# Retention and gate projection emitted in turns, QK norm emitted one head ahead, and the conv diagonals built by GpSimd and ScalarE

### Which function is being tuned?

```python
def even_mixer(h, w_in, gn_g, conv_w, conv_b, ln_g, ln_b, w_out):
    q, k, v, g, u = jnp.split(h @ w_in, [512, 1024, 2048, 3072], axis=-1)
    o = retention_chunkwise(rotary(q), rotary(k) * 128 ** -0.5, v)   # chunks of 128
    o = jax.nn.silu(g) * head_groupnorm(o, gn_g)
    a, gate = jnp.split(u, 2, axis=-1)
    y = depthwise_causal_conv(a * jax.nn.sigmoid(gate), conv_w) + conv_b   # width 31
    c = jax.nn.silu(layernorm(y, ln_g, ln_b))
    return jnp.concatenate([o, c], axis=-1) @ w_out

def odd_mixer(h, w_qkv, qn_g, kn_g, w_o):
    q, k, v = jnp.split(h @ w_qkv, 3, axis=-1)
    q, k = rmsnorm(per_head(q), qn_g), rmsnorm(per_head(k), kn_g)
    return stick_breaking(q, k, v) @ w_o

for layer in range(2):
    h = h + mixer[layer](rmsnorm(h, norm_mix_g[layer]))
    n = rmsnorm(h, norm_mlp_g[layer])
    h = h + jnp.square(jax.nn.relu(n @ w1[layer])) @ w2[layer]
```

### What was edited?

Three parts of the first phase change. Retention and the gate projection become two Python generators, whose steps are recorded in turns: one channel group of the gate projection, then one of the three parts of a retention chunk. The diagonal blocks of the convolution get two buffers; 16 of the 31 blocks are made by GpSimd in one instruction and 15 by ScalarE in one instruction each, in place of one VectorE instruction for all. In the QK norm the projection and the square of head pair n+1 are recorded before the rest of head pair n, and banks go round all seven.

```diff
@@ -356,8 +356,11 @@
             mmctr = [0]
             hnctr = [0]
 
+            mm_set = [[0, 1, 2]]
+
             def mm_bank():
-                i = mmctr[0] % 3
+                st = mm_set[0]
+                i = st[mmctr[0] % len(st)]
                 mmctr[0] += 1
                 return pp[:, i, :], b_pp[i]
 
@@ -464,8 +467,8 @@
                 b_ocT = [Buf(f"ocT{i}") for i in range(16)]
                 hdn = sb(es0, "hdn", [128, 8, 30 + TN], BF16)
                 b_hdn = [Buf(f"hdn{i}") for i in range(8)]
...
                 b_hdn = [Buf(f"hdn{i}") for i in range(8)]
-                dg = sb(es0, "dg", [128, 31, 128], BF16)
-                b_dg = Buf()
+                dg2 = [sb(es0, f"dg{i}", [128, 31, 128], BF16) for i in range(2)]
+                b_dg2 = [[Buf(), Buf()], [Buf(), Buf()]]
...
+                    def ret_gen():
+                        for c in range(TCH):
+                            i2 = c % 2
...
+                            K.op(dve, lambda e, i2=i2, bank=bank, mb=mb: e.tensor_tensor(
+                                out=scT[i2][:], in0=bank.rearrange("p (h t) -> p h t", h=4), in1=mb, op=ALU.mult),
+                                reads=[bb, b_c], writes=[b_scT[i2]])
+                            yield
...
+                            K.op(aux, lambda e, c=c: e.tensor_tensor(out=og[:], in0=tmpn[:], in1=sgb[:, c, :], op=ALU.mult),
+                                 reads=[b_tmpn, b_sg], writes=[b_og])
+                            yield
+
+                            def tro(e):
...
+                            K.op(act, lambda e, c=c: e.activation(out=ocT[:, 0:8, c * 128:(c + 1) * 128],
+                                                                   in_=tp[:].rearrange("p (k t) -> p k t", k=8), func=AF.Copy),
+                                 reads=[b_tp], writes=b_ocT[0:8])
+
+                            yield
...
+                    def ag_gen():
+                        for j in range(2):
+                            wa, bwa = load_w(s_win, 0, 3072 + j * 512)
+                            wg, bwg = load_w(s_win, 0, 4096 + j * 512)
+                            for cc in range(4):
+                                ch = j * 4 + cc
+                                banka, bba = mm_bank()
+                                bankg, bbg = mm_bank()
+
...
+                                K.op(dve, lambda e, i2=i2, ch=ch, bank=banka: e.tensor_tensor(
+                                    out=hdn[:, ch, 30:30 + TN], in0=bank[:, 0:TN], in1=sig[i2][:], op=ALU.mult),
+                                    reads=[bba, b_sig[i2]], writes=[b_hdn[ch]])
+                                yield
+                    _rg, _ag = ret_gen(), ag_gen()
+                    _dr = _da = False
+                    while not (_dr and _da):
+                        if not _da:
+                            try:
+                                next(_ag)
+                            except StopIteration:
+                                _da = True
+                        if not _dr:
+                            try:
+                                next(_rg)
+                            except StopIteration:
+                                _dr = True
                     sum_ps = pp[:, 3, 0:TN]
                     sq_ps = pp[:, 4, 0:TN]
                     for ch in range(8):
                         cwv = convw[:].rearrange("p (w c) -> p w c", c=8)[:, :, ch]
-                        K.op(aux, lambda e, cwv=cwv: e.tensor_tensor(
-                            out=dg[:], in0=ident.unsqueeze(1).broadcast_to([128, 31, 128]),
-                            in1=cwv.unsqueeze(2).broadcast_to([128, 31, 128]), op=ALU.mult),
-                            reads=[b_c, b_convw], writes=[b_dg])
+                        dg = dg2[ch % 2]
+                        b_dga, b_dgb = b_dg2[ch % 2]
+                        K.op(pool, lambda e, cwv=cwv, dg=dg: e.tensor_tensor(
+                            out=dg[:, 0:16, :], in0=ident.unsqueeze(1).broadcast_to([128, 16, 128]),
+                            in1=cwv[:, 0:16].unsqueeze(2).broadcast_to([128, 16, 128]), op=ALU.mult),
+                            reads=[b_c, b_convw], writes=[b_dga])
+
+                        def dgb(e, dg=dg, ch=ch):
+                            ins = None
+                            for w in range(16, 31):
+                                ins = e.activation(out=dg[:, w, :], in_=ident, func=AF.Copy,
+                                                   scale=convw[:, w * 8 + ch:w * 8 + ch + 1])
+                            return ins
+                        K.op(act, dgb, reads=[b_c, b_convw], writes=[b_dgb])
                         bank, bb = mm_bank()
 
-                        def cvf(e, ch=ch, bank=bank):
+                        def cvf(e, ch=ch, bank=bank, dg=dg):
                             ins = None
                             for w in range(31):
                                 ins = e.matmul(bank[:, 0:TN], lhsT=dg[:, w, :], rhs=hdn[:, ch, w:w + TN],
                                                start=(w == 0), stop=(w == 30))
                             return ins
-                        K.op(pe, cvf, reads=[b_dg, b_hdn[ch]], writes=[bb])
+                        K.op(pe, cvf, reads=[b_dga, b_dgb, b_hdn[ch]], writes=[bb])
...
+                    mm_set[0] = [0, 1, 2, 3, 4, 5, 6]
+                    qk_items = [(cb, j) for cb in range(4) for j in range(4)]
+                    qk_state = {}
+
+                    def qk_A(n):
+                        cb, j = qk_items[n]
...
+                        K.op(pe, mmf, reads=[bw] + b_hnT, writes=[bb])
+                        i2 = n % 2
+                        K.op(act, lambda e, i2=i2, bank=bank: e.activation(out=sqh[i2][:], in_=bank[:, 0:TN],
+                                                                          func=AF.Square),
+                             reads=[bb], writes=[b_sqh[i2]])
+                        qk_state[n] = (bank, bb, hp, cb < 2)
+
+                    def qk_B(n):
+                        bank, bb, hp, isq = qk_state[n]
                         dstT = qTst if isq else kTst
                         b_dst = b_B6[0] if isq else b_B6[1]
-                        for j in range(4):
-                            hp = (cb % 2) * 4 + j
-                            bank, bb = mm_bank()
-
-                            def mmf(e, wt=wt, j=j, bank=bank):
...
-                            K.op(pe, mmf, reads=[bw] + b_hnT, writes=[bb])
-                            i2 = hp % 2
-                            K.op(act, lambda e, i2=i2, bank=bank: e.activation(out=sqh[i2][:], in_=bank[:, 0:TN],
-                                                                              func=AF.Square),
-                                 reads=[bb], writes=[b_sqh[i2]])
-                            bank2, bb2 = mm_bank()
-                            K.op(pe, lambda e, i2=i2, bank2=bank2: e.matmul(bank2[:, 0:TN], lhsT=blk, rhs=sqh[i2][:],
-                                                                            start=True, stop=True),
-                                 reads=[b_sqh[i2], b_c], writes=[bb2])
-                            K.op(act, lambda e, i2=i2, bank2=bank2: e.activation(out=rsh[i2][:], in_=bank2[:, 0:TN],
-                                                                                func=AF.Sqrt, bias=EPS, scale=1.0 / 64),
-                                 reads=[bb2], writes=[b_rsh[i2]])
-                            K.op(dve, lambda e, i2=i2: e.reciprocal(out=rsh[i2][:], in_=rsh[i2][:]),
-                                 reads=[b_rsh[i2]], writes=[b_rsh[i2]])
-                            gc = 0 if isq else 1
-                            K.op(dve, lambda e, i2=i2, bank=bank, hp=hp, dstT=dstT, gc=gc: e.scalar_tensor_tensor(
-                                out=dstT[:, hp, :], in0=bank[:, 0:TN], scalar=gqk[:, gc:gc + 1], in1=rsh[i2][:],
-                                op0=ALU.mult, op1=ALU.mult), reads=[bb, b_rsh[i2], b_gqk], writes=[b_dst])
+                        i2 = n % 2
+                        bank2, bb2 = mm_bank()
+                        K.op(pe, lambda e, i2=i2, bank2=bank2: e.matmul(bank2[:, 0:TN], lhsT=blk, rhs=sqh[i2][:],
+                                                                        start=True, stop=True),
+                             reads=[b_sqh[i2], b_c], writes=[bb2])
+                        K.op(act, lambda e, i2=i2, bank2=bank2: e.activation(out=rsh[i2][:], in_=bank2[:, 0:TN],
+                                                                            func=AF.Sqrt, bias=EPS, scale=1.0 / 64),
+                             reads=[bb2], writes=[b_rsh[i2]])
+                        K.op(dve, lambda e, i2=i2: e.reciprocal(out=rsh[i2][:], in_=rsh[i2][:]),
+                             reads=[b_rsh[i2]], writes=[b_rsh[i2]])
+                        gc = 0 if isq else 1
```

(178 more changed lines are left out.)

8 lines of the change are left out of this document (2 added, 6 removed).

### Where does the old version spend its time?

The page is one execution under the profiler, slowest core; times in us unless marked ns, Lnnn a source line. Parts: engine busy times, 40 slices in busy tenths (PEclk is TensorE's granted clock), DMA queues, the critical chain, the costliest instruction groups (busy, mean ns, idle before and its releaser), DMA issues.

```text
span 11280.6 us, 108262 instructions; the slowest of 8 cores (11214.9 to 11280.6 us)
## 1 busy us (share of the span) xinstructions
PE 7264.4 (64%) x33894; PEld 3172.3 (28%) x34059; DVE 3976.0 (35%) x4759; ACT 4758.9 (42%) x7208; POOL 356.8 (3%) x476
## 2 busy tenths in 40 slices
PE   3656566575656666575756666666666666677777
PEld 1223233232323233232322222222222222233333
DVE  2244343434433333424344444444444444311111
ACT  1121212212121221212168888888888888711111
POOL 0000000000000000000000000000000000021111
PEclk8777777787777776676768777777767777788888
DMA  7773131322313131322210000000000000155544
GB/s 134 136 138 99 64 124 58 114 85 86 94 61 118 53 126 53 103 79 92 84 39 1 12 12 1 12 1 12 1 12 1 12 1 1 43 163 167 164 161 162
DMA packets 734541, 811.96 MB, mean 72 GB/s; under 512 B 47712, under 2 KB 683280, under 8 KB 731936
## 3 DMA queue, kind: packets, MB, share of 16 engines
q1 hardware_dynamic: 704416, 748.40, 21.0%
q0 software_dynamic: 29568, 56.63, 3.8%
HBM read 801.57 MB, written 116.65 MB: 81 GB/s over the span
## 4 chain that ended last, share of the span: by engine, by line
PE 44%; ACT 19%; DVE 18%; issue 10%; DMA 8%; DVEq 0%; ACTq 0%; SPq 0%; POOL 0%; POOLq 0%
ACT tt L922 9%; PE pp L425 8%; PE pp L408 8%; PE pp L705 5%; PE pp L932 4%; DVE rsh L802 4%; PE pp L915 3%; ACT ee L894 3%; DVE dg L696 3%; PE pp L949 3%; ACT spb L905 3%; PE pp L884 2%; PE pp L754 2%; DMA s_w<-mlp_w 2%; PE pp L515 2%
## 5 line engine op out<-in xcount | busy, mean ns | idle before, releaser
L939 DVE TENSOR_TENSOR ww<-ee,tt 128x768 bf16<-128x768 f32 (+2 forms) x1584 | 1448.2, 914 | 2332.4 <-ACT tt L922 2326.2
L932 PE MATMUL pp<-spb,cbf 128*128 128x384 bf16 (+2 forms) x2992 | 884.6, 386 | 1353.5 <-ACT tt L922 1353.5
L905 ACT ACTIVATE spb<-ee 128x768 bf16<-128x768 f32 (+2 forms) x1584 | 1278.7, 807 | 602.6 <-DVE ee L899 354.1
L894 ACT ACTIVATE ee<-pp 128x768 f32<-128x768 f32 (+2 forms) x1584 | 1217.7, 769 | 25.5 <-PE pp L884 0.8
L922 ACT ACTIVATE tt<-pp 128x768 f32<-128x768 f32 (+2 forms) x1584 | 1202.8, 759 | 8.2 <-PE pp L915 1.1
L915 PE MATMUL pp<-spb,cbf 128*128 128x384 bf16 (+2 forms) x3168 | 991.2, 405 | 64.5 <-ACT tt L922 63.9
L705 PE MATMUL pp<-hdn,dg 128*128 128x384 bf16 x2728 | 667.3, 422 | 252.5 <-DVE dg L696 252.5
L932 PEld LDWEIGHTS pp<-spb,cbf 128*128 128x128 bf16 x2992 | 197.5, 99 | 1751.0 <-issue 1751.0
L949 PE MATMUL pp<-ww,Vh 128*64 128x384 bf16 (+2 forms) x3168 | 648.9, 407 | 1.4 <-DVE ww L939 1.3
L884 PE MATMUL pp<-QT,KT 64*128 64x384 bf16 (+2 forms) x3168 | 620.1, 388 | 17.3 <-DMA KT<-s_kT 15.6
L696 DVE TENSOR_TENSOR dg<-cbf,convw 128x3968 bf16<-128x3968 bf16 x88 | 377.6, 4291 | 602.5 <-PE pp L705 602.5
(11 more groups left out here) (139 smaller groups left out, 7134.2 us busy)
## 6 DMA issues: line engine op xcount, KB each, us to landing
wslot<-s_w SPq DMA_DIRECT2D x352, 1024.0 KB
wslot<-s_win SPq DMA_DIRECT2D x110, 1024.0 KB
wslot<-s_wqkv SPq DMA_DIRECT2D x66, 1024.0 KB
wslot<-s_wout SPq DMA_DIRECT2D x44, 1024.0 KB
wslot<-s_wo SPq DMA_DIRECT2D x22, 1024.0 KB
s_h<-hresa SPq DMA_DIRECT2D x11, 1536.0 KB
hresb<-s_h SPq DMA_DIRECT2D x11, 1536.0 KB
s_w<-mlp_w POOLq DMA_DIRECT2D x16, 1024.0 KB, 14.0
```

Of the source, the lines that this page charges most:

```text
L894: K.op(act, lambda e, i3=i3, z=z, q0=q0: e.activation(out=ee[i3][:, :, q0:TN], in_=z[:, :, q0:TN], func=AF.Exp), reads=b_z[i2], writes=[b_ ...
L905: K.op(act, lambda e, i3=i3, q0=q0: e.activation(out=spb[i3][:, :, q0:TN], in_=ee[i3][:, :, q0:TN], func=AF.Ln, bias=1.0, scale=1.0), read ...
L932: ins = e.matmul(accps[:, h, q0:TN], lhsT=stri, rhs=spb[i3][:, h, q0:TN], start=False, stop=True, skip_group_check=True)
L939: K.op(dve, lambda e, i2=i2, i3=i3, q0=q0: e.tensor_tensor(out=ww[i2][:, :, q0:TN], in0=ee[i3][:, :, q0:TN], in1=tt[i2][:, :, q0:TN], op=A ...
```

### How long did it take before?

| | |
|---|---|
| Time, median of 2 runs | 11326.86 us (11295.77 to 11357.95) |
| Profiled execution: time / span | 11282.35 us / 11280.6 us |
| Spans of the 8 cores | 11214.9 to 11280.6 us |
| Mean granted TensorE clock | 0.765 to 0.768 of full |
| PE busy | 7264.4 us, 64% |
| ACT busy | 4758.9 us, 42% |
| DVE busy | 3976.0 us, 35% |
| POOL busy | 356.8 us, 3% |

### What happened to the run time?

Run time went up by 0.99%.

The changed kernel took 11489.76 us (median of 20 runs), the kernel before on the same chip 11320.28 us (19 runs). The ratio is 1.0099, 95% interval 1.0057 to 1.0142: about 1% slower, not the 1.5% of the two medians, because it leaves out the slow runs, mostly ones in which the cores of one die had a lower granted clock than those of the other. The profiled execution took 11434.74 us.

The account below looks back on a forecast made before the run. It took the token-tile phase as chains of engines waiting for each other, attention untouched: 11327 - 200 (QK norm) + 150 (convolution) - 80 (retention and gate in turns) = about 11200 us, 8 times in 10 between 11050 and 11340.

Parts of the forecast that it names:

- The failed step: Convolution's diagonal build: the second diagonal buffer helps GpSimd's half, so no cost was put on that half.
- The doubt that it kept: Diagonal build: GpSimd's half over twice the assumed time, or ACT copies 0.5 us each, adds 260 us, giving 11460 us.
- the likeliest outcome in the prediction: Whole kernel: time within 2% of the kernel before, chance 0.72.
- QK norm: Token-tile phase: next head's matmuls and square issued first, DVE sets the pace at 3.2 us a head; 200 us saved.
- Retention and gate in turns: Token-tile phase: one gate step in three falls under the long DVE chain; 7 us a tile, 80 us saved.
- The feared table loads: Retention and gate stage: Sigmoid and Sqrt alternate on ACT with table loads, one reason for only 7 us a tile.
- The ScalarE half of the build: Convolution: ACT evicts before building its 15 blocks; 1.6 us a channel on 88 channels, 140 us lost, about 150 with lower clock.

### Why was the prediction wrong?

**The main cause.** The forecast was 11200 us, faster, and 8 times in 10 between 11050 and 11340; measured were 11489.76 us against 11320.28, slower. The change split the build of the convolution's 31 diagonal blocks, which VectorE did in one instruction: 16 went to GpSimd, 15 to ScalarE. In the first tile the builds of GpSimd stand in its list behind all 120 transfers that convert the weights, nearly every one of which waits for an earlier one. GpSimd comes to them at 728.7 us; the first convolution before ran at 257.75 us. PE stands still for 505.1 us, and the first tile ends at 973 to 1001 us, not at 520 to 533. Four edits move it as that list says. With VectorE making GpSimd's blocks in the first tile alone, that tile took 499 to 534 us and the profiled run 10978.42 us, against 11372.46 us for the kernel before on that chip. With VectorE making all the blocks as before it took 511 to 532 us. With 48 of the transfers put behind the builds it ended at 755 to 788 us. The split added alone to the kernel before made it 989 to 1015 us and the kernel 11870.9 us, ratio 1.0385.

The failed step was the cost of GpSimd's half, which the prediction put at nothing: it took the second diagonal buffer to hide that half in every tile. The doubt that it kept was "if GpSimd's half takes over twice what I assume", 3 us more a channel. So it asked how long GpSimd's instruction takes, and not when its engine is free. The instruction takes 3.64 us, and after the first tile PE never waited for it in the changed kernel. The 11460 us that this doubt gave lies near the measured time by luck: it stood for 260 us spread over 88 channels, and the cost was one stall of some 460 us, less gains larger than forecast. That the ratio stayed within 2%, the likeliest outcome in the prediction, is luck for the same reason.

That the conversions held GpSimd was in the groups of the kernel before (80 transfers of the MLP weights with 492.3 us idle before them, 486.8 of it waits for a DMA), and its busy share of 3% hid it: an engine that waits for transfers counts as idle, and its list is still blocked. The Trainium skill, "DMA: Bandwidth & Descriptors", section "Anatomy of one DMA — SWDGE (gpsimd) path", says that the DMA engines don't wait on semaphores and that any such wait is held on the sequencer that issues. By that rule a wait ahead of a transfer also holds the computation behind it, and the trace agrees: 384.7 us of waits for DMA ahead of 80 transfers, and the build 0.5 us after the last issue.

**QK norm: the mechanism was right, the size a little low.** The step said that with the next head pair's matmuls issued first, the 3.2 us of reciprocal and product on DVE set the pace, for 200 us. The wait of DVE for ACT's square root fell from 278.9 to 70.8 us, and in the timeline of a tile the reciprocals start 3.18 us apart, without idle time between them. With this part alone a tile took 467 to 471 us against 491 to 495, and the stretch behind the last tile 83 us against 108. At 21 us for ten tiles and 25 us for the last, that is about 235 us. Its one run took 11024.11 us, 164 less than the kernel before beside it; some 50 of what is missing lie in its slowest core's last stage, 1544 us, which the change leaves alone.

**Retention and gate in turns: mis-sized by half.** Predicted 80 us, 7 a tile. A kernel with the QK norm part alone takes 470 us for a tile, and one that has the turns as well 454 us: 16 us, some 170 us over eleven tiles. The forecast took the gate matmuls that stand ahead of retention work as mostly lost. In the trace the two stages together take 66 us, where they took 84.5, and the longer mixed stage also hides the loads of the gate's weights: ahead of the gate's second matmul group PE stood idle 65.4 us over all tiles before, 42.0 us of it for weights, and 2.5 us after. That is 63 of the 170 us; how the rest divides was not tried. The feared table loads are there, 33 for the sigmoid and 33 for retention's square root where there were 11 and 11, and are cheaper than what is hidden. Their mean is 1283 ns; the Trainium skill, "ScalarE: Activation LUTs", section "What ACT_TABLE_LOAD costs", gives the same figure for the load. The 1380 ns of drain that it adds is not to be seen as idle time here. In the timeline of a tile 0.41 us, a wait for DVE, lies ahead of the load for the square root. The sigmoid's load then follows the square root with no idle time, and each function starts within 0.02 us of the end of its load.

**The ScalarE half of the build: right, a little low.** The step said that evictions come before the 15 copies in ACT's list, so the second buffer hides nothing of them: 1.6 us a channel, 140 us. The gap from last eviction to next convolution grew from 3.50 to 5.09 us. PE waits 368.0 us for ACT's diagonals, against 252.5 us for VectorE's before. Putting the old build of VectorE back brings a tile from 468 to 454 us, so 13 to 14 us a tile, some 150 us over eleven.

**The sum as it should have stood**, from tiles that no lower granted clock stretched: QK norm -235, turns -170, split +135 in ten tiles, first tile's stall +460 (989 against 527 on core 1), and some -40 given back in the second tile, where the conversions are over (it goes from 496 us with the old build to 468, where the split by itself adds 14). That makes +150 us; the measured ratio of 1.0099 is +112 us.

The two profiled runs can also be compared core by core. Up to the start of attention the changed kernel takes 37 to 148 us longer, 86 us on average: 450 to 479 us more in the first tile, 52 to 89 less in the second, 224 to 337 less in the third to eleventh together, and 23 to 30 less behind the last. It is less than +150 because the kernel before had more tiles at a lower clock (third to eleventh tile 488 to 524 us, undisturbed ones about 491; changed, 461 to 500 and about 467). Whether the change or chance made these fewer is open. On the slowest core, which is 153 us longer, only 37 us lie in the phase that was changed; 4 lie in attention and 111 in the last stage, whose code is the same.

### What carries over to other kernels?

Before you move work to an idle engine, read what stands ahead of it in that engine's list, for the first tile as well as for the steady one: transfers with waits between them block a queue for hundreds of microseconds while the engine shows 3% busy. A one-time cost must be compared with the gain over all tiles, here 460 us against 23 us for each undisturbed tile (491 to 468). And a second buffer hides only what is recorded ahead of the work that it should overlap; ScalarE's copies stood behind the evictions and stayed in the chain.

### What did the runs show of the hardware that was not expected?

- A stall pays a little back. While PE stood still, GpSimd was through with its conversions at 714 to 742 us; in the kernel before, with nothing held up, they took until 856 to 874 us beside the weight loads. With the stall removed in the first tile the second one took 587 to 599 us, and with it removed there too 501 to 522 us, against 468 us. Of what was then left on core 0, 47 us, PE spent 35.4 waiting for weights.
- The last stage of the same code took 1478 to 1503 us on most cores and 1544 to 1671 us on some, in the changed kernel (granted clock 0.74 to 0.77 in its first half on cores 2 to 5, 0.85 to 0.87 on the others) and in the experiments alike. That is as much as the whole effect of the change, and only the comparison of stages tells them apart. Wherever it came, it struck neighbouring cores in pairs: 2 and 3, 4 and 5 in the changed kernel; 6 and 7 with the old build (1671 and 1667 us) and with the QK norm alone (1544 and 1552); 0 and 1, 6 and 7 with the split alone; 0 and 1 with the later conversions.
- GpSimd's product of two broadcast operands, 128x2048 bf16, took 3.64 us, 1.8 ns an element in each partition, where its 128x384 square from f32 took 827 ns, 2.2 ns an element.
